# Two-pass spread of the experts' rows, with the routing weight in VectorE's accumulation

### What does this kernel compute?

```python
def moe_swiglu(h2, w_router, w_gate, w_up, w_down):
    logits = (h2 @ w_router).astype(jnp.float32)
    top_logits, top_idx = lax.top_k(logits, TOP_K)          # TOP_K = 2 of 8
    top_w = jax.nn.softmax(top_logits, axis=-1)
    ...                                                     # rows sorted by expert: xs, sizes
    hid = jax.nn.silu(lax.ragged_dot(xs, w_gate, sizes)) * lax.ragged_dot(xs, w_up, sizes)
    y = lax.ragged_dot(hid, w_down, sizes)                  # 1024 -> 3584 -> 1024
    y = y * top_w.reshape(-1)[order][:, None].astype(y.dtype)
    return jnp.zeros_like(h2).at[tok].add(y.astype(h2.dtype))
```

### What was edited?

The weight is taken out of the transposed matrix: CHOICEW goes, CHOICE itself is transposed, and VectorE multiplies by the weight as it adds a spread (`scalar_tensor_tensor`, its scalar at an address computed from the loop's index). YE becomes a high and a low part in fp32r: ScalarE writes the high part, VectorE subtracts for the low part after each expert's last tile. Each spread is two fp32r matmuls in place of one f32 matmul. The buffers move into unused halves of the turned operands, and are cleared by multiplications with zero at the start of the experts.

```diff
--- before.py
+++ after.py
@@ -366,10 +366,9 @@
         HIDT2 = [y.rearrange("p k s -> p (k s)")[:, 0:1024].rearrange("p (b k s) -> p b k s", b=2, k=4) for y in YT]
         SG2 = PRf[:, 2048:3072].rearrange("p (b c) -> p b c", b=2)
         XG = [h.rearrange("p k s -> p (k s)")[:, 0:1024].rearrange("p (k s) -> p k s", k=KD) for h in HT]
-        YE = PRf[:, 4096:5120].rearrange("p (b c) -> p b c", b=2)
+        YE = [h.rearrange("p k s -> p (k s)")[:, 1024:2048].rearrange("p (b c) -> p b c", b=2) for h in HT]
         CHOICE = PRf[:, 5120:5376].rearrange("p (t s) -> p t s", t=T)
-        CHOICEW = PRf[:, 5376:5632].rearrange("p (t s) -> p t s", t=T)
-        CHOICET = PRf[:, 5632:6144].rearrange("p (b t s) -> p b t s", b=2, t=T)
+        CHOICET = YT[0].rearrange("p k s -> p (k s)")[:, 1024:1536].rearrange("p (b t s) -> p b t s", b=2, t=T)
 
 
         index_roped = sem("index_keys_roped")
@@ -437,6 +436,7 @@
         xh_high = sem("expert_hidden_high_ready")
         hidden_ready = sem("hidden_ready")
         hid_turned = sem("hidden_turned")
+        down_high = sem("down_high_ready")
         down_read = sem("down_read")
         hg_scores = sem("hgrn_scores_full")
         hg_masked = sem("hgrn_scores_masked")
@@ -1111,14 +1111,15 @@
                     if bank == 5:
                         pe.wait_ge(gathered_read, m * 2 + 2)
                     for t in range(T):
-                        tr = nc.tensor.transpose(PS[:, bank, t * P:(t + 1) * P], CHOICEW[:, t, :], ident)
+                        tr = nc.tensor.transpose(PS[:, bank, t * P:(t + 1) * P], CHOICE[:, t, :], ident)
                     tr.then_inc(choice_turned, 1)
 
                 def spread(m, half, s, bank=5):
 
                     if bank == 5:
                         pe.wait_ge(spread_read, m * 4 + s + 1)
-                    nc.tensor.matmul(PS[:, bank, :], CHOICET[:, half, s // 2, :], YE[:, s % 2, :], start=True,
+                    nc.tensor.matmul(PS[:, bank, :], CHOICET[:, half, s // 2, :], YE[0][:, s % 2, :], start=True, stop=False)
+                    nc.tensor.matmul(PS[:, bank, :], CHOICET[:, half, s // 2, :], YE[1][:, s % 2, :], start=False,
                                      stop=True).then_inc(spread_full, 1)
 
                 gather(0, 0)
@@ -1529,8 +1530,6 @@
                 nc.scalar.activation(ROUTE[:, :, 2, 0:8], ROUTE[:, :, 2, 0:8], ACT.Exp).then_inc(act_to_dve, 1)
 
             def experts(st):
-                act.drain().then_inc(down_read, 1)
-
                 def gather(m, kk, bank=5):
                     act.wait_ge(gathered, m * 2 + kk + 1)
                     nc.scalar.activation(XG[0][:, 4 * kk:4 * kk + 4].rearrange("p k s -> p (k s)"), PS[:, bank, :],
@@ -1568,8 +1567,8 @@
                                 act.wait_ge(tile_used, i * PAIR + STATIC + h + 1)
                                 nc.scalar.activation(SG2[:, par], PS[:, par], ACT.Silu).then_inc(xsilu_ready, 1)
                         act.wait_ge(tile_used, i * PAIR + STATIC + (half + 1) * (PAIR // 2))
-                        nc.scalar.activation(YE.rearrange("p b c -> p (b c)"), PS[:, 6:8].rearrange("p b c -> p (b c)"),
-                                             ACT.Copy).then_inc(down_read, 1)
+                        nc.scalar.activation(YE[0].rearrange("p b c -> p (b c)"), PS[:, 6:8].rearrange("p b c -> p (b c)"),
+                                             ACT.Copy).then_inc(down_high, 1)
 
             run = dict(setup=setup, product=product, pairs=pairs, index=index,
                        sticks=sticks, retention=retention, hgrn_scale=hgrn_scale, hgrn_heads=hgrn_heads,
@@ -2350,8 +2349,6 @@
                 for n in range(SPLIT - 1):
                     low_part(STATIC + n, st["expert_tiles"][n])
                 v.tensor_scalar(MERGED[:], X[:], ALPHA, None, ALU.mult)
-                v.memset(YE, 0.0)
-                v.memset(CHOICET[:, 1], 0.0)
                 dve.wait_ge(pe_to_dve, c.add("pe_to_dve"))
                 v.tensor_reduce(L, PS[:, 0:T, 0:16].rearrange("p t (i e) -> p t e i", i=2), AX, ALU.add)
                 dve.drain()
@@ -2399,6 +2396,10 @@
             def experts(st):
                 dve.drain().then_inc(xh_ready, 2)
                 dve.drain().then_inc(spread_read, 1)
+                for part in YE:
+                    v.tensor_scalar(part.rearrange("p b c -> p (b c)"), MERGED[:, 0], 0.0, None, ALU.mult)
+                v.tensor_scalar(CHOICET[:, 1].rearrange("p t s -> p (t s)"), MERGED[:, 0, 0:T * P], 0.0, None, ALU.mult)
+                dve.drain().then_inc(down_read, 1)
 
                 def choose(m):
 
@@ -2408,9 +2409,6 @@
                     for t in range(T):
                         v.tensor_scalar(CHOICE[:, t], C("slots"), ROUTE[:, t, 3, bass.ds(at, 1)],
                                         ROUTE[:, t, 1, bass.ds(at, 1)], ALU.is_equal, ALU.mult)
-                    dve.drain()
-                    for t in range(T):
-                        v.tensor_scalar(CHOICEW[:, t], CHOICE[:, t], ROUTE[:, t, 2, bass.ds(at, 1)], None, ALU.mult)
                     dve.drain().then_inc(choice_ready, 1)
 
                 def gather(m, kk, bank=5):
@@ -2422,7 +2420,9 @@
                 def spread(m, s, bank=5):
                     dve.wait_ge(spread_full, m * 4 + s + 1)
                     acc = MERGED[:, s // 2, s % 2 * NB:(s % 2 + 1) * NB]
-                    v.tensor_tensor(acc, acc, PS[:, bank], ALU.add).then_inc(spread_read, 1)
+                    last = (m + T * N_EXPERTS - 1) % (T * N_EXPERTS)
+                    v.scalar_tensor_tensor(out=acc, in0=PS[:, bank], scalar=ROUTE[:, s // 2, 2, bass.ds(last, 1)], in1=acc,
+                                           op0=ALU.mult, op1=ALU.add).then_inc(spread_read, 1)
 
                 choose(0)
                 gather(0, 0)
@@ -2453,6 +2453,9 @@
                                 v.tensor_tensor(HID2[:, par], SG2[:, par], PS[:, 2 + par], ALU.mult).then_inc(xh_ready, 1)
                                 if j == 1:
                                     choose(m + 1)
+                        dve.wait_ge(down_high, m + 1)
+                        v.tensor_tensor(YE[1].rearrange("p b c -> p (b c)"), PS[:, 6:8].rearrange("p b c -> p (b c)"),
+                                        YE[0].rearrange("p b c -> p (b c)").bitcast(F32), ALU.subtract).then_inc(down_read, 1)
                 n_experts = passes * N_EXPERTS
                 for s in range(4):
                     spread(n_experts, s, bank=s)
```

### Where does the old version spend its time?

The page is one execution under the profiler, slowest core; times in us unless marked ns, Lnnn a source line. Parts: engine busy times, 40 slices in busy tenths (PEclk is TensorE's granted clock), DMA queues, the critical chain, the costliest instruction groups (busy, mean ns, idle before and its releaser), DMA issues.

```text
span 3248.7 us, 38581 instructions
## 1 busy us (share of the span) xinstructions
PE 3092.7 (95%) x15010; PEld 2526.1 (78%) x15010; DVE 2298.4 (71%) x2134; ACT 1757.2 (54%) x1647; POOL 46.1 (1%) x28
## 2 busy tenths in 40 slices
PE   8999999999998999999989999979999999999998
PEld 6777887877887787777878877767787787877876
DVE  7886556886556556765455667658887887887888
ACT  4564445465444444553334445536676676766765
POOL 0000000100000000000000000000000000000000
PEclk9999999999999999999999999989999999999999
DMA  6434555434555454335554543339998998999997
GB/s 242 143 130 145 187 183 175 159 117 135 183 185 188 157 169 156 130 112 180 189 168 157 181 154 123 113 118 339 334 362 304 350 354 302 358 338 312 364 327 266
DMA packets 351081, 697.25 MB, mean 215 GB/s; under 512 B 12225, under 2 KB 17217, under 8 KB 350785
## 3 DMA queue, kind: packets, MB, share of 16 engines
q1 hardware_dynamic: 347024, 687.75, 61.8%
q10 hardware_dynamic: 3888, 7.07, 0.7%
HBM read 693.73 MB, written 1.05 MB: 214 GB/s over the span
## 4 chain that ended last, share of the span: by engine, by line
PE 75%; DVE 10%; DMA 5%; ACT 4%; DVEq 3%; issue 3%; PEld 0%; ACTq 0%; POOL 0%; PEldq 0%; SPq 0%
PE banks L641 22%; PE banks L643 21%; PE banks L642 21%; DVE weights_low L1594 4%; ACT weights_high L1194 2%; DMA weights_raw<-in_moe_w_down_dram 2%; PE banks L796 1%; DMA weights_raw<-in_moe_w_up_dram 1%; DMA weights_raw<-in_moe_w_gate_dram 1%; PE banks L678 1%; PE banks L1106 1%; PE banks L1121 1%; PE banks L753 1%; ACT weights_transposed L1373 1%; PE banks L782 1%
## 5 line engine op out<-in xcount | busy, mean ns | idle before, releaser
L1594 DVE TENSOR_TENSOR weights_low<-weights_raw,weights_high 128x2048 fp32r<-128x2048 f32 (+1 forms) x658 | 1490.7, 2269 | 532.5 <-ACT weights_high L1194 526.8
L1194 ACT ACTIVATE weights_high<-weights_raw 128x2048 fp32r<-128x2048 f32 (+1 forms) x658 | 1247.7, 1898 | 578.4 <-PE banks L643 454.2
L641 PE MATMUL banks<-weights_high,h_transposed_high 128*128 128x512 f32 x2784 | 1122.6, 403 | 28.7 <-DVE weights_low L1594 15.3
L643 PE MATMUL banks<-weights_high,h_transposed_low 128*128 128x512 f32 x2784 | 1087.9, 391 | 11.5 <-issue 11.5
L642 PE MATMUL banks<-weights_low,h_transposed_high 128*128 128x512 f32 x2784 | 1086.0, 390 | 0.0
L641 PEld LDWEIGHTS banks<-weights_high,h_transposed_high 128*128 128x128 f32 x2784 | 527.5, 189 | 163.4 <-issue 23.5
L643 PEld LDWEIGHTS banks<-weights_high,h_transposed_low 128*128 128x128 f32 x2784 | 526.9, 189 | 123.8 <-issue 12.8
L642 PEld LDWEIGHTS banks<-weights_low,h_transposed_high 128*128 128x128 f32 x2784 | 527.9, 190 | 109.4 <-issue 8.6
L641 PE MATMUL banks<-weights_high,y_transposed_high 128*128 128x512 f32 x1096 | 433.5, 396 | 9.1 <-DVE y_transposed_low L2446 4.6
L643 PE MATMUL banks<-weights_high,y_transposed_low 128*128 128x512 f32 x1096 | 427.2, 390 | 0.0
L642 PE MATMUL banks<-weights_low,y_transposed_high 128*128 128x512 f32 x1096 | 427.0, 390 | 0.0
(11 more groups left out here) (308 smaller groups left out, 2068.2 us busy)
## 6 DMA issues: line engine op xcount, KB each, us to landing
weights_raw<-in_w_in_dram SPq DMA_DIRECT2D x152, 1024.0 KB, 5.0
weights_raw<-in_moe_w_gate_dram SPq DMA_DIRECT2D x114, 1024.0 KB, 6.6
weights_raw<-in_moe_w_up_dram SPq DMA_DIRECT2D x112, 1024.0 KB, 6.5
weights_raw<-in_moe_w_down_dram SPq DMA_DIRECT2D x112, 1024.0 KB, 6.4
weights_raw<-in_w_up_dram SPq DMA_DIRECT2D x32, 1024.0 KB, 5.6
weights_raw<-in_w_down_dram SPq DMA_DIRECT2D x32, 1024.0 KB, 5.0
weights_raw<-in_ffn_w_gate_dram SPq DMA_DIRECT2D x10, 1024.0 KB, 5.1
weights_raw<-in_ffn_w_up_dram SPq DMA_DIRECT2D x10, 1024.0 KB, 5.1
```

What stands on the lines that cost most here:

```text
L641: nc.tensor.matmul(out_of[t], lhs(0, k, t), high[:, k], start=begin, stop=False)
L643: mm = nc.tensor.matmul(out_of[t], lhs(1, k, t), high[:, k], start=False, stop=end)
L1194: nc.scalar.activation(tile_view(WH, h % SPLIT, tile), tile_view(raw, h % RAW, tile), ACT.Copy).then_inc(high_ready, 1)
L1594: v.tensor_tensor(tile_view(WL, h % SPLIT, tile), tile_view(raw, h % RAW, tile), tile_view(WH, h % SPLIT, tile).bitcast(F32), ALU.subtract ...
```

### How long did it take before?

| what | value |
|---|---|
| median of three runs (lowest to highest) | 3247.16 us (3246.65 to 3254.41) |
| profiled execution: time, span | 3250.54 us, 3248.7 us |
| busy in the span: PE, DVE, ACT | 95%, 71%, 54% |
| in 2200 to 3110 us, by stretches of 130 us: DMA share | 0.94 to 0.96 |
| ScalarE's copy of an expert's result, PSUM to YE (line 1571), 128x1024 | 1027 ns |
| VectorE's subtraction of a high part from 128x1024 in PSUM (line 2319) | 1200 ns |
| VectorE's addition of a spread (line 2425), 128x512 from PSUM | 684 ns |
| VectorE, before the experts: scaling 128x2048 f32 (line 2352); clearing YE and CHOICET (lines 2353, 2354) | 1.22 us; 0.91 and 0.27 us |
| last four spreads, eight matmul records on the chain that ended last (line 1121) | 3.71 us |

### Did it help?

Run time stayed within half a per cent, down by 0.45%.

| | before | after |
|---|---|---|
| median of six runs (lowest to highest) | 3247.25 us (3244.12 to 3258.28) | 3235.83 us (3230.79 to 3243.29) |
| ratio, with 95% interval | | 0.9955 (0.9937 to 0.9973) |
| profiled execution, span | 3248.7 us | 3232.7 us |

The kernel became 11.4 us faster by the medians, and the profiled pair differs by 16.0 us. The page after: span, and the busy time of each engine with its share and instructions.

What follows compares the result with a forecast made beforehand. It took TensorE to set the pace in the experts' stage, the DMA following closely. Terms: -12.8 - 0.4 - 1.8 + 1 = -14 us, about 2 us taken back by the DMA: -12 us, 3235 us, range 3228 to 3246.

Steps and rivals of the forecast that it cites:

- The shorter spread: Loop's 32 spreads on TensorE: two fp32r passes take 0.46 us instead of 0.86, saving 0.40 us each, 12.8 us.
- the weighted addition: VectorE's addition of a spread: the scalar's address costs perhaps 0.1 us per spread, hidden.
- The shorter `choose`: VectorE loses two multiplications and a drain, 0.68 us per expert; a third counted, 8 x 0.23 = 1.8 us saved.
- The DMA taking back 2 us: Where TensorE gets ahead of the loads, the DMA takes back about 2 us of the 14 us gain.
- The end: Last four spreads save 1.6 us, but YE's low part, about 1.2 us, comes before them: net -0.4 us.
- The start: About 1.5 us of clearing replaces memsets of 1.18 us and goes onto the path: +1 us with the shorter `choose`.
- The subtraction of the low part after each expert: VectorE's 1.2 us per expert falls while ScalarE makes the next high part (1.9 us), so it costs nothing.
- The way to a slower kernel: Low parts 2.5 us later per expert, DMA swallowing shorter spreads: 20 against 12.8 us, about 3256 us; slower by over 0.3%: 0.08.

### Why was the prediction right, and where single steps missed?

**The main cause is the shorter spread on TensorE.** In the experts' stage TensorE sets the pace, and a spread was one f32 matmul of 128x512, which cost it 0.86 us from start to start; two fp32r passes cost 0.45 us. The tiles with the 32 spreads of the loop took 116.08 us before and 103.90 us after in the profiled executions, 12.2 us less, where the prediction had 12.8 us. With the two passes alone, the weight left in the choice matrix, the kernel took 3235.63 us for 3250.39 us before, ratio 0.9958 (0.9944 to 0.9973), and these tiles took 102.77 us; with the weight's move alone they stayed at 116.09 us. The Trainium skill says in "FP8 and Floating Point Precision", section "TensorE Precision Notes", that true FP32 takes four passes through the array; the trace agrees, 0.86 us being 3.7 times the 0.23 us of one fp32r pass of the same size.

**The time was right**: 3235 us was forecast, 3235.83 us was measured, ratio 0.9955 (0.9937 to 0.9973) to before. That the number came within 1 us is luck: the same change measured 11.4 us here and 19.3 us in a second set of runs (3231.45 us for 3250.79 us), and 16.0 us in the profiled pair, where 12 us were forecast. Behind it are terms that missed in opposite directions:

- *The shorter spread: right, a little under-sized, and not wholly hidden on VectorE.* A tile with its spread took 3.63 us before and 3.18 us after where nothing waited, 0.45 us less, where the prediction had 0.40 us. Of the 14.4 us that 32 of these make, 12.2 us came: the weight loads of ten spreads waited for VectorE's previous addition, 3.2 us together, and tiles took up to 3.46 us. The prediction called the weighted addition hidden, at a guessed 0.1 us; it took 745 ns for the plain one's 684 ns, and with the plain one the same wait was 1.1 us.
- *The shorter `choose` (which makes an expert's 0/1 matrix): mis-sized.* The prediction counted a third of the 0.68 us saved, 1.8 us over eight experts. All of it came: the wait of TensorE's next product behind `choose` fell from 0.88 to 0.20 us at every expert, 8 x 0.68 = 5.4 us. The weight's move alone gave a ratio of 0.9981 (0.9971 to 0.9992), and the change with the two multiplications put back into `choose` took 3240.64 us against 3231.45 us for the change beside it. The wait already stood in the trace of before, as 0.88 us of idle time in front of one product per expert; VectorE's whole delay was TensorE's.
- *The DMA taking back 2 us: not seen, but not excluded.* Between 2200 and 3240 us ScalarE's waits for weights to land came to 109.5 us before, and to 101.7 and 109.0 us in two executions of the changed kernel: they did not grow. The time from an expert's spreads to the next expert's gather fell by 8.4 us in the profiled pair (722.7 to 714.3 us), of which 5.4 us are `choose`, but only by 2.9 us in the second execution (719.8 us). The waits for low parts behind that scatter by more than the 2 us in question.
- *The end: wrong in sign.* -0.4 us was forecast, +0.89 us came, and +1.73 us in a second execution. The high and low part of the expert's result put the last spreads 1.63 us later (the 1.2 us forecast plus a hand-over), and of the 1.6 us that the shorter matmuls were to give only 0.75 us came, because VectorE's four additions, 2.73 us in one run, then set the end.
- *The start: wrong in sign.* +1 us was forecast, -0.25 us came from the scaling of MERGED to the first gather. The two memsets (0.91 and 0.27 us) stood ahead of the router's first reduction and held it up; without them it started 1.13 us after the scaling began, where it was 2.48 us, which paid for the 1.10 us by which the first gather then came later.
- *The subtraction of the low part after each expert: right, but narrow.* It cost the loop nothing, as forecast: from the copy of a result to the first spread the edges inside a turn took 8.05 us before and after. Done twice, it cost some 0.87 us at each of these edges, because there only 0.20 us of VectorE's wait for ScalarE were left; where the loop jumps, ScalarE loads a table first (1.28 us), and there nothing was lost.
- *The way to a slower kernel: not taken.* It had VectorE's low parts come 2.5 us later per expert; TensorE's weight loads waited for them 18.3 and 22.4 us in two executions, for 27.4 us before. Its own figures, 20 us against 12.8 us, give 3254 us and not the 3256 us named.

A term that the prediction did not have: the first spread of an expert comes later where the weight is in the addition. From the first gather, or the copy of a result, to the first spread, eight experts together took 92.0 us before and 90.3 us with the two passes alone, and 93.1 to 95.0 us in five executions with the weighted addition (the one with the subtraction doubled left out). The loop has two experts per turn, so it jumps at every other edge between experts. The difference to before lies at the three edges with this jump, 43.6 us before and 42.9 us with the two passes alone against 45.3 to 46.7 us; the other four edges stayed at 8.05 to 8.07 us. At the three edges TensorE stops, and its products behind the stop run at the lower clock (1.2 GHz) for a while. The stops and what the slow products lost make 18.2 us before, 17.5 us with the two passes alone, and 20.0 to 21.3 us in the five others; what is left of the edges is 25.3 to 25.5 us in all of them. So the whole difference is in the stops and the slow products behind them, and no addition of VectorE stands in these edges.

What stays open is whether the weight's move lengthens these stops or whether they only differ from execution to execution: two executions without it stand against five with it. The weighted addition by itself is seen best in two kernels that both have the two passes and the long `choose`: with the weight left in the matrix the ratio was 0.9958 (0.9944 to 0.9973), with the weight in the addition 0.9968 (0.9957 to 0.998). The intervals overlap, so a cost of some 3 us is neither shown nor excluded. What the weight's move nets beyond the sign isn't settled either; the two passes alone (0.9958) and the whole change (0.9955, and 0.9939 in a second set of runs) lie inside each other's intervals or next to them.

### What carries over to other kernels?

Where TensorE sets the pace, an f32 matmul is worth splitting: here two fp32r passes, with the second operand in a high and a low part, cost half of it (0.45 us for 0.86 us). Two passes are enough when the first operand loses nothing in fp32r, as a 0/1 matrix does; a weight in it is rounded, and no run here measured what that loses. The extra subtraction is free as far as VectorE would be waiting for ScalarE anyway, so read that wait at every kind of edge and take the shortest. Look in the trace for the one product per expert that waits for the same engine each time: work taken out of that engine ahead of it counted in full here, not in part. Count the end of the kernel apart from the loop, because there nothing hides the added step.

### What did the runs show of the hardware that was not expected?

After the loop's jump TensorE stops in the middle of a tile, five products into the next expert: in the changed kernel it stood for 4.38 us ahead of the product at 2702.24, waiting for nothing that the trace shows, and the products behind it came every 0.43 us instead of 0.23. The timeline of PE after, then the busy times by stretch (start and end, length, busy time and count of each engine, granted clock, DMA share, GB/s):

```profile
2702.24 0.79 PE L643 MATMUL banks<-weights_high,h_transposed_low 128*128 128x512 f32 x1 [4.38 <-issue]
2702.83 0.63 PE L641 MATMUL banks<-weights_high,h_transposed_high 128*128 128x512 f32 x1
2703.26 0.63 PE L642 MATMUL banks<-weights_low,h_transposed_high 128*128 128x512 f32 x1
...
2707.35 0.40 PE L643 MATMUL banks<-weights_high,h_transposed_low 128*128 128x512 f32 x1
2707.59 0.40 PE L641 MATMUL banks<-weights_high,h_transposed_high 128*128 128x512 f32 x1
```

```profile
2695.00:2700.00 5.00, 2.24 (x9) 1.23 (x7) 3.43 (x2) 4.17 (x4) 0.00 (x0) 1.00 1.04 386
2700.00:2705.00 5.00, 2.76 (x7) 2.19 (x8) 2.29 (x1) 0.11 (x1) 0.00 (x0) 0.53 0.70 236
2705.00:2710.00 5.00, 5.00 (x19) 4.01 (x18) 2.29 (x1) 4.02 (x4) 0.00 (x0) 0.79 0.41 156
```

The granted clock reads 1.00 (2.4 GHz) up to 2700, in the stop, and the 0.43 us products are at half of it (1.2 GHz), back at full speed by 2707.35, where they follow each other at 0.24 us again. So this stop of 4.4 us costs some 2 us more (11 products x 0.2 us); three such stops stand in every kernel here, 3.4 to 4.4 us each, and what the slow products behind them lost was 1.4 to 3.0 us each. The Trainium skill says in "Runtime: NRT & Kernel Launch", section "Instruction fetch mechanics", that a taken branch to a target outside the fetched window waits for a fetch; the row with no engine as releaser fits that, and no run here took the jump away.
